# Low parts of 11 weight chunks a layer made by an adding transfer in a convolutional feed-forward's down projection

## What was changed

Of the 16 chunks of each down stage, eleven (3 to 13, `ADDED`) get their low part without VectorE. ScalarE writes the negated rounded part, Copy(-`raw`), straight into `w_lo`; GpSimd then issues a transfer that adds `raw` to what stands in `w_lo`, waits until it has landed, and raises `lo_ready` in VectorE's place, after a wait that keeps the counts in order. VectorE skips these chunks and waits ahead of chunk 14 until chunk 13 is counted. GpSimd's sums of squares are interleaved with the transfers by chunk number.

```diff
+        def finish_pool(pool, squares=0, used=0, add_low=None, added=()):
+            at = 0
+            for n in range(SPLIT):
+                for c in (2 * n + 1, 2 * n + 2):
+                    if c in added:
+                        add_low(at)
+                        at += 1
+                if n == 0:
+                    continue
                 pool.wait_ge(square_ready.sem, square_ready.at(squares + n + 1))
...
+                ADDED = range(3, 2 * KT - 2)
...
+                        def down_hi(j):
+                            ahead(split_hi, act, n1, 2 * KT, 1)(j // 2, j % 2)
+                            if j + 1 in ADDED:
+                                s, size = (n1 + j + 1) % 2, FH * P
+                                act.activation(w_lo[:, s, 0:size], raw[:, s, 0:size], ACT.Copy, scale=-1.0)\
+                                    .then_inc(negated.sem, 1)
...
                         for j in range(1, 2 * KT - 1):
-                            down(j // 2, j % 2)
+                            if j + 1 not in ADDED:
+                                if j + 1 == ADDED.stop:
+                                    dve.wait_ge(lo_ready.sem, PRIME + n1 + ADDED.stop)
+                                down(j // 2, j % 2)
...
+                        def add_low(n):
+                            s, size = (n1 + ADDED[n]) % 2, FH * P
+                            pool.wait_ge(negated.sem, negated.at(n + 1))
+                            pool.dma_start(w_lo[:, s, 0:size], raw[:, s, 0:size], accum_op=ALU.add)\
+                                .then_inc(low_added.sem, 16)
+                            pool.wait_ge(low_added.sem, low_added.at(16 * n + 16))
+                            pool.wait_ge(lo_ready.sem, PRIME + n1 + ADDED[n])
+                            pool.sem_inc(lo_ready.sem, 1)
+
+                        finish_pool(pool, 2 * KT, KT - 1, add_low, ADDED)
```

More of the change, by code:

```diff
@@ L338, in program @@
         dve_chain, act_chain = signal("dve_chain"), signal("act_chain")
+        negated = signal("negated")
+        low_added = Signal(ctx.enter_context(nc.semaphore("low_added")), 0)
         gates_ready, decay_ready, inflow_ready, state_ready = (
@@ L3584, in finish_scalar @@
             act.activation(work[:, n, :], b[:, :], ACT.Copy).then_inc(z_ready.sem, 1)
-        def finish_pool(pool, squares=0, used=0):
-            for n in range(1, SPLIT):
+        def finish_pool(pool, squares=0, used=0, add_low=None, added=()):
[7 more added lines that the diff above has]
+                    continue
                 pool.wait_ge(square_ready.sem, square_ready.at(squares + n + 1))
@@ L3591, in finish_pool @@
                                    ALU.add).then_inc(square_used.sem, 1)
+            for n in range(at, len(added)):
+                add_low(n)
         def post_tiles(pe, nb, tiles, hi, lo, first, c=None, used=0):
@@ L4400, in _ @@
                         act.preload_act_table_set(LOG_EXP)
+                        def down_hi(j):
[4 more added lines that the diff above has]
+                                    .then_inc(negated.sem, 1)
                         for n in range(SPLIT):
                             for u in range(0 if n else 1, 2):
-                                ahead(split_hi, act, n1, 2 * KT, 1)(n, u)
+                                down_hi(2 * n + u)
                             act.wait_ge(chunk_used.sem, PRIME + n1 + 2 * n + 2)
@@ L4406, in _ @@
                         for j in range(2 * SPLIT, 2 * KT - 1):
-                            ahead(split_hi, act, n1, 2 * KT, 1)(j // 2, j % 2)
+                            down_hi(j)
                         if more:
@@ L4487, in _ @@
                         for_chunks(pool, FT, body)
-                        finish_pool(pool, 2 * KT, KT - 1)
+                        def add_low(n):
[7 more added lines that the diff above has]
+                        finish_pool(pool, 2 * KT, KT - 1, add_low, ADDED)
             counts = {name: next_counts().get(name, 0) + FINISH.get(name, 0) for name in {**next_counts(), **FINISH}}
             counts["rounded"] += FT
-            end_stage(frame_ready=FT, act_ready=FT, product_ready=FT, rest_ready=FT, conv_a=2 * FT, conv_b=2 * FT, part_ready=2 * FT, **counts)
+            low_added.advance(16 * len(ADDED))
+            end_stage(negated=len(ADDED), frame_ready=FT, act_ready=FT, product_ready=FT, rest_ready=FT, conv_a=2 * FT, conv_b=2 * FT, part_ready=2 * FT, **counts)
             post[0] = nb
```

## The program it belongs to

```python
h = rms_norm(x, g_pre_ffn[l])
u = depthwise_conv_centred(h @ w_up[l], conv_w[l], conv_b[l])
a, b = jnp.split(u, 2, axis=-1)
f = jax.nn.gelu(a) * b
x = x + rms_norm(f @ w_down[l], g_post_ffn[l])
```

## Where the time went without the edit

| | us |
|---|---|
| time before, median of 2 runs | 3524.52 |
| lowest and highest run | 3523.41, 3525.64 |
| span of the profiled execution, first to last instruction | 3520.3 |
| TensorE busy in the span | 3490.1 |
| VectorE busy | 2179.8 |
| ScalarE busy | 1553.2 |
| GpSimd busy | 476.5 |

### One profiled run, no edit

The page is one execution under the profiler, slowest core; times in us unless marked ns, Lnnn a source line. Parts: engine busy times, 40 slices in busy tenths (PEclk is TensorE's granted clock), DMA queues, the critical chain, the costliest instruction groups (busy, mean ns, idle before and its releaser), DMA issues.

```text
span 3520.3 us, 56261 instructions
## 1 busy us (share of the span) xinstructions
PE 3490.1 (99%) x21768; PEld 3035.8 (86%) x21768; DVE 2179.8 (62%) x3388; ACT 1553.2 (44%) x2476; POOL 476.5 (14%) x445
## 2 busy tenths in 40 slices
PE   9999999999999999999999999999999999999998
PEld 8998878998899888788998887888888988888887
DVE  7963676994499445655895455656662545566643
ACT  5542545553455343544553333445432323454432
POOL 1022104002300230033002201021110000021110
PEclk9999999999999999999999999999999999999999
DMA  4332222233333322211233333222222333132222
GB/s 144 108 121 106 90 84 84 96 107 119 111 107 107 119 94 92 99 68 61 96 107 122 106 114 126 87 108 88 95 89 99 131 119 107 62 119 96 96 98 82
DMA packets 66658, 357.48 MB, mean 102 GB/s; under 512 B 7200, under 2 KB 16944, under 8 KB 37680
## 3 DMA queue, kind: packets, MB, share of 16 engines
q1 hardware_dynamic: 62368, 342.19, 27.3%
q0 software_dynamic: 3968, 12.59, 1.1%
q10 hardware_dynamic: 144, 0.26, 0.0%
HBM read 341.37 MB, written 13.63 MB: 101 GB/s over the span
## 4 chain that ended last, share of the span: by engine, by line
PE 92%; POOL 2%; ACT 2%; DVE 2%; issue 1%; DMA 1%; DVEq 0%; ACTq 0%; SPq 0%
PE bank L437 16%; PE bank L438 16%; PE bank L439 16%; PE banks L437 6%; PE banks L439 6%; PE banks L438 6%; PE bank L987 5%; PE bank L989 5%; PE bank L988 5%; POOL f_g_lo L1380 2%; PE banks L988 1%; PE banks L987 1%; PE banks L989 1%; PE banks L3909 1%; PE bank L3939 1%; PE bank L3922 1%
## 5 line engine op out<-in xcount | busy, mean ns | idle before, releaser
L401 DVE TENSOR_TENSOR w_lo<-raw,w_hi 128x2048 fp32r<-128x2048 f32 (+2 forms) x232 | 475.2, 2048 | 599.9 <-ACT w_hi L396 583.8
L396 ACT ACTIVATE w_hi<-raw 128x2048 fp32r<-128x2048 f32 (+2 forms) x223 | 371.8, 1667 | 701.9 <-PE bank L439 595.6
L437 PE MATMUL bank<-x_hi,w_hi 128*128 128x512 f32 (+1 forms) x1336 | 516.3, 386 | 0.0
L438 PE MATMUL bank<-x_lo,w_hi 128*128 128x512 f32 (+1 forms) x1336 | 506.8, 379 | 0.0
L439 PE MATMUL bank<-x_hi,w_lo 128*128 128x512 f32 (+1 forms) x1336 | 506.6, 379 | 0.0
L437 PE MATMUL banks<-x_hi,w_hi 128*128 128x512 f32 (+1 forms) x832 | 322.8, 388 | 1.8 <-POOL x_lo L650 1.8
L438 PE MATMUL banks<-x_lo,w_hi 128*128 128x512 f32 (+1 forms) x832 | 318.1, 382 | 0.0
L439 PE MATMUL banks<-x_hi,w_lo 128*128 128x512 f32 (+1 forms) x832 | 318.0, 382 | 0.0
L437 PEld LDWEIGHTS bank<-x_hi,w_hi 128*128 128x128 f32 x1336 | 251.3, 188 | 60.3 <-issue 14.4
L437 PE MATMUL bank<-f_g_hi,w_hi 128*128 128x512 f32 (+1 forms) x792 | 294.3, 372 | 3.3 <-POOL f_g_lo L1380 3.3
L439 PEld LDWEIGHTS bank<-x_hi,w_lo 128*128 128x128 f32 x1336 | 251.2, 188 | 47.7
(11 more groups left out here) (607 smaller groups left out, 8304.9 us busy)
## 6 DMA issues: line engine op xcount, KB each, us to landing
raw<-in_weights SPq DMA_DIRECT2D x216, 1024.0 KB, 4.8
raw<-in_weights SPq DMA_DIRECT2D x96, 704.0 KB, 4.1
X<-x_kept SPq DMA_DIRECT2D x5, 2048.0 KB, 9.7
x_kept<-X SPq DMA_DIRECT2D x6, 1024.0 KB, 5.2
raw<-in_weights SPq DMA_DIRECT2D x8, 768.0 KB, 4.1
x_kept<-X SPq DMA_DIRECT2D x2, 2048.0 KB, 14.3
work<-in_rpb POOLq DMA_DIRECT2D x12, 256.0 KB, 2.9
stats<-in_rpb POOLq DMA_DIRECT2D x12, 256.0 KB, 3.0
```

The costliest lines, as they stand in the source:

```text
L396: act.activation(w_hi[:, s, 0:size], raw[:, s, 0:size], ACT.Copy).then_inc(hi_ready.sem, 1)
L401: dve.tensor_tensor(w_lo[:, s, 0:size], raw[:, s, 0:size], w_hi[:, s, 0:size].bitcast(F32), ALU.subtract).then_inc(lo_ready.sem, 1)
L437: pe.matmul(out, wh[:, w], hi(k), start=first and n == 0, stop=False, skip_group_check=not group)
L438: pe.matmul(out, wh[:, w], lo(k), start=False, stop=False, skip_group_check=not group)
```

## Timing with the edit

The kernel now needs 0.87% more time.

The changed kernel took 3552.9 us, median of 2 runs (3552.62 and 3553.18), against 3524.52: a ratio of 1.0087, with a 95% interval of 1.0071 to 1.0104. It is 28.4 us slower by the two medians, 0.8%, within the 2% and within the range. Beside the experiments the kernel before took 3522.3 us, and against that it is 30.6.

The account below looks back on a forecast made before the run. The prediction took TensorE, busy throughout the down stages, as the bound. The profiled span of 3520.3 us plus 35 us of waits and overlap plus 4.2 us around the span gave 3559.5, rounded to 3560 us, range 3530 to 3655.

Parts of the forecast that it names:

- What bounds the kernel: Down stages: TensorE is busy throughout, nobody waits for VectorE, so removing 22 subtractions (35.9 us busy time) is worth nothing.
- The chain and its pace: Odd added chunks, six a layer: slot free to landing 10.2 us against 7.48, so TensorE waits 2.7 us each.
- 2.15 + 2 x 2.07 = 6.3 us: GpSimd's adding transfer, issue to landing: fixed part plus two reads of 704 KB at 349 GB/s.
- The prediction's estimate with that rule, 5.3 us: Adding transfer at about half a copy's rate, with the skill's figures: 5.3 us, each odd chunk 1.7 us late.
- My hand-overs: Three hand-overs around GpSimd's transfer in a chunk's chain, put at 0.3 us together.
- so it adds nothing: Even chunks, ready after 9.3 us, add no wait, since the odd chunk's wait moves their need to 10.2 us.
- My 0.2 us a pair: Down stages: weight loads' data overlapping the other slot's adding transfer, 0.2 us a pair of chunks, 3 us in all.
- The clock: Rival: TensorE's waits in the down stages lower its clock, 5.1 us a fall, 3619 us with all twelve; chance 0.2.
- the deciding point: TensorE's clock falls only behind a wait clearly above 2.3 us; a 1.5 us wait had left it at 1.00.
- The 32 + 3 us of the forecast: Twelve odd-chunk waits of 2.7 us in the two down stages, 32 us, plus 3 us for loads overlapping transfers.
- Hidden: Rival: the adding transfer takes 3.7 to 4.2 us, costing 7 us at most, 3525 to 3532 us; chance 0.12.
- Slow adding: Rival: the adding transfer takes 10.0 us, each odd chunk 6.4 us late, 77 us, 3602 us; chance 0.19.

Follow-up runs that it names:

- e3: The changed kernel with the negated copies kept but no adding transfer, VectorE subtracting as before: 3520.66 us, ratio 0.9996.
- e4: The changed kernel with a plain copy of the same bytes in place of the adding transfer, low part left out: 3526.27 us, ratio 1.0009.
- e6: The changed kernel with SyncE's loads of the down chunks cut to 128 columns in place of 1408: 3555.86 us, ratio 1.0094.
- e1: The changed kernel with ScalarE writing the negated copy ahead of the rounding instead of behind it: 3539.97 us, ratio 1.0047.
- e5: The changed kernel with the adding transfer on only the first 704 of the 1408 columns: 3530.04 us, ratio 1.0020.
- e2: e1 with, in addition, an odd chunk's two ScalarE copies ahead of the bank's Square and Copy: 3556.37 us, ratio 1.0093.
- e7: e2 with GpSimd's order changed too, the transfer of chunk 2n + 3 ahead of the sum of squares n: 3534.92 us, ratio 1.0032.

## Afterwards

### Why the prediction was right

*What bounds the kernel.* Right. VectorE's 22 subtractions were worth nothing: e3 and e4, with and without them, are both within 0.1% of the kernel before (ratios 0.9996 and 1.0009).

*The chain and its pace.* Right: TensorE waits at added chunks, released by GpSimd behind a landing, six odd ones a layer in e6, and a pair of chunks takes 17.3 us in place of 14.96 (forecast 17.7). e1 takes 1.27 us out of the chain and 13 us off the time; e4 takes 2.0 out and all but 4 us off.

*The term that was off.* "I take both reads at the observed rate: 2.15 + 2 x 2.07 = 6.3 us." A landing without collision took 5.4. The 349 GB/s of the earlier trace rows were read from loads out of HBM; two passes inside SBUF come to 400 to 450 (3.6 us by the queue at e4, 3.2 to 3.4 by the landings at e5). That a second pass has to be paid for held as a price: 5.4 against 3.4 us. The "Collectives: The Full Stack" page of the Trainium skill (Why ReduceScatter is half of AllGather) names the second source read as the cause, for the additions of a ReduceScatter. The prediction's estimate with that rule, 5.3 us, is close to the 5.4 measured; the read itself is not shown here. My hand-overs were too short, 0.3 us where 0.45 were measured. Together the odd chunk was 2.0 us late and not 2.7.

*The even chunks.* "so it adds nothing" was right for the sum and wrong for the profile: even chunks waited too in the change, because landings stretched to 8.6 us beside the loads. My 0.2 us a pair for this was not needed, since such a wait only replaces one at the next odd chunk (e6).

*The clock.* The rival did happen, in small. Right behind the first of the second layer's waits, when TensorE had started again, the granted clock fell, as in the earlier trace rows, but for a third of the time (view by windows of the change, the clock third from the end):

```profile
3426.00:3427.00 1.00, 0.00 (x0) 0.00 (x0) 0.00 (x0) 1.00 (x2) 0.00 (x0) 1.00 0.48 90
3427.00:3428.00 1.00, 0.90 (x3) 0.76 (x4) 0.00 (x0) 0.81 (x1) 0.00 (x0) 0.72 0.00 0
3428.00:3430.00 2.00, 2.00 (x7) 1.52 (x6) 0.00 (x0) 0.00 (x0) 0.86 (x1) 0.50 0.74 248
3430.00:3431.00 1.00, 1.00 (x4) 0.81 (x3) 0.00 (x0) 0.00 (x0) 0.00 (x0) 0.57 1.11 304
3431.00:3432.00 1.00, 1.00 (x6) 0.79 (x5) 0.00 (x0) 0.00 (x0) 0.00 (x0) 1.00 1.08 225
```

Read from the shares: 0.56 + 2.0 + 0.86 = 3.4 us at 1.2 GHz, which leave 1.7 us of work undone. It happened once in each layer, so 3.4 us in all, where I had priced a fall at 5.1. I had put the deciding point at a wait clearly above 2.3 us, with the 1.5 us at L2758 on the safe side. Neither held: these falls came behind waits of 2.1 and 2.0 us, and in the changed kernel the clock also fell behind the wait at L2758 (there L2760, 1.6 us, ended at 1495.34), in work that the change does not touch:

```profile
1495.00:1499.00 4.00, 3.66 (x5) 1.60 (x6) 3.68 (x10) 2.86 (x5) 2.25 (x3) 0.57 0.86 345
```

In e6 it fell behind two of the twelve waits of about 2.0 us. Why one wait brings the clock down and the next of the same length does not stays open.

*The sum by measured terms:* 21.9 us of waits, 3.4 of clock and 4.9 of starting again are 30.2 of the span's 31.2 us. The 32 + 3 us of the forecast left out the last two and had the first too large. These errors offset each other, so that 35 comes so near to 28.4 is in part luck.

*The other rivals.* Hidden: no, by 2.0 us, though the copy alone very nearly would have been (e4). Slow adding: no landing reached 10 us.

### What to carry to other kernels

Before work is moved off an engine that nobody waits for, ask how long the replacement takes from the freed buffer to the finished one: with two slots the chain must fit into the work on the other slot, and 2 us too much there came back every second chunk. An addition in a transfer kept the DMA engines nearly twice as long as a copy of the same bytes. And when a step is put earlier on one engine, the order on the engine that takes over has to be changed with it, or the gain is lost (e2 against e7: 21 us).

No version of this change beat the kernel before; the best whole one, e7, is 12.7 us slower.

### What the runs showed of the hardware that was not expected

- A 128x1408 copy inside SBUF issued by GpSimd lands in 3.4 us, sooner than the same 704 KB from HBM by SyncE (4.0 in the same run).
- An adding transfer keeps GpSimd for 0.87 us at its issue, a copy for 0.56; half the columns take as long to issue as all (0.87).
- An adding transfer of 704 KB keeps the 16 DMA engines for about 3.6 us, a copy for about 1.9 (e4), one of half the columns for about 1.9 (e5).
- Beside 704 KB loads an adding transfer lands up to 3.2 us later in the change (8.6 against 5.4) and up to 3.9 later in e2 (9.3).
- Behind waits of 1.6 to 2.1 us the granted clock fell to 0.50 for 3.4 us in some cases and stayed at 1.00 in others (e6: two of twelve).
- A wait of TensorE costs about 0.27 us more than the idle time that the view shows.
